# Even layer: the first group's heads normed and rotated during the third chunk of the QKV product, and the band mask added by f32r products

## The diff under test

The norming of all tiles and the rotation of the first group's latent tiles go ahead of the copies of the third chunk, on ScalarE and VectorE. The second group's latent tile 0 is rotated by GpSimd, tile 1 by VectorE with a scratch area of its own. TensorE turns the first group right after the third chunk, then computes six of the eight slots of modulation part 1, turns the second group, and computes the last two slots. The banks of the turns and the split of their copies between ScalarE and VectorE change. The identity and the band are copied once to an f32r tile, and the mask products read that.

```diff
@@ -50,6 +50,8 @@
 
 
 EVEN_BANKS = [(0, 1, 4, 5), (2, 3, 6, 7)]
+
+TURN_BANKS = (2, 3, 6, 0, 1, 5, 4, 2, 3, 6)
 ODD_BANKS = [(0, 1, 2, 7), (0, 1, 2, 7), (3, 4, 5, 6), (0, 1, 2, 7), (3, 4, 5, 6), (0, 1, 2, 7)]
...
@@ -210,6 +212,7 @@
                 qk_t = sb("qk_t", [P, 10, N], F32, s)
                 mod_row = sb("mod_row", [P, N], F32, s)
                 cond = sb("cond", [P, KD, COND], F32, s)
+                band = sb("band", [P, 3 * P], F32R, s)
             with ExitStack() as s:
                 f_gate = sb("f_gate", [P, 2, D], F32, s)
                 f_tmp = sb("f_tmp", [P, 2, D], F32, s)
@@ -336,8 +339,8 @@
             return p[b][i] if isinstance(p, list) else p[:, b, i, :]
 
 
-        rot_a, rot_b = (qk_t[:, 3 * g:3 * g + 3, :].rearrange("p a b -> p (a b)")[:, 0:4 * 320].rearrange(
-            "p (m h c) -> p m h c", m=4, c=32) for g in range(2))
+        rot_a, rot_b, rot_c = (qk_t[:].rearrange("p a b -> p (a b)")[:, i:i + 4 * 320].rearrange(
+            "p (m h c) -> p m h c", m=4, c=32) for i in (0, 5 * N, 5 * N + 4 * 320))
 
         def rotate(eng, chain, t, g, rot):
 
@@ -572,12 +575,9 @@
 
             pool.wait_ge(const_loaded, 16)
 
-            pool.wait_ge(gemms[0]["act"], 6)
-            pool.wait_ge(gemms[0]["dve"], 6)
             pool.wait_ge(qk["ssq"], 1)
-            for t in range(LAT_TILES):
-                rotate(pool, chain, t, 1, rot_b).then_inc(qk["pool"], 1)
-                pool.wait_ge(qk["pool"], t + 1)
+            pool.wait_ge(gemms[0]["act"], 5)
+            rotate(pool, chain, 0, 1, rot_b).then_inc(qk["pool"], 1)
             pool.memset(rpb_sb[:], 0.0).then_inc(st["pool"], 1)
             pool.wait_ge(st["pool"], 4)
             pool.wait_ge(mixed, 1)
@@ -752,20 +752,26 @@
                         ins = act.activation(dst, src, ACT.Copy)
                     ins.then_inc(gemms[0]["act"], 1)
                 split_to(WIN0_S + 2 * n + 4)
-
-            act.wait_ge(gemms[0]["dve"], 6)
-            act.wait_ge(gemms[0]["act"], 6)
-            for t in range(TILES):
-                act.activation(qk_t[:, 2 * t:2 * t + 2, :].rearrange("p a b -> p (a b)")[:, 0:QK_E], qkv[:, t, 0:QK_E],
-                               ACT.Square).then_inc(qk["sq"], 1)
-            act.wait_ge(qk["ssq"], 1)
-            act.activation(qk_root(), qk_ssq(), ACT.Sqrt, scale=1.0 / DH, bias=eps[:, 0:1]).then_inc(qk["root"], 1)
+                if n == 1:
+                    act.wait_ge(gemms[0]["dve"], 4)
+                    act.wait_ge(gemms[0]["act"], 4)
+                    for t in range(TILES):
+                        act.activation(qk_t[:, 2 * t:2 * t + 2, :].rearrange("p a b -> p (a b)")[:, 0:QK_E], qkv[:, t, 0:QK_E],
+                                       ACT.Square).then_inc(qk["sq"], 1)
+                    act.wait_ge(qk["ssq"], 1)
+                    act.activation(qk_root(), qk_ssq(), ACT.Sqrt, scale=1.0 / DH, bias=eps[:, 0:1]).then_inc(qk["root"], 1)
+                    load_table(ACT.Exp)
+
+            def turned_copy(i):
+                act.wait_ge(qk["t"], i + 1)
+                act.activation(qk_t[:, i, :], ps[:, TURN_BANKS[i], :], ACT.Copy,
+                               scale=SCALE if i % 5 < 4 else 1.0).then_inc(qk["act"], 1)
+
+            for i in range(5):
+                turned_copy(i)
+            turned_copy(6)
+            turned_copy(8)
             mod_copy(1, 7)
-            load_table(ACT.Exp)
-            for i in range(0, 10, 2):
-                act.wait_ge(qk["t"], i + 1)
-                act.activation(qk_t[:, i, :], ps[:, 1 + i % 6, :], ACT.Copy,
-                               scale=SCALE if i % 5 < 4 else 1.0).then_inc(qk["act"], 1)
             attention_act(act, attns[0], even_plan, qkv_p, qkv_pt, mod_copy, split_to, load_bias,
                           lambda: gate(gates[0], f_gate, (0, 1), (2, 0)))
@@ -1108,6 +1114,33 @@
             by_pair = sink_row[:].rearrange("p (i c) -> p c i", i=2)
             chain.add(dve.tensor_copy(sink[:].rearrange("p (c i) -> p c i", i=2), by_pair))
             chain.add(dve.tensor_scalar(neg_sink[:].rearrange("p (c i) -> p c i", i=2), by_pair, -1.0, None, ALU.mult))
+            dve.tensor_copy(band[:], const[:, C_IDENT:C_WIN + 2 * P]).then_inc(st["vec"], 1)
+
+            def normed_heads():
+                for t in range(TILES):
+                    dve.wait_ge(qk["sq"], t + 1)
+                    sq = qk_t[:, 2 * t:2 * t + 2, :].rearrange("p a b -> p (a b)")[:, 0:QK_E]
+                    ins = dve.tensor_reduce(qk_ssq()[:, 10 * t:10 * t + 10], sq.rearrange("p (h d) -> p h d", d=DH), AX_X, ALU.add)
+                ins.then_inc(qk["ssq"], 1)
+                dve.wait_ge(qk["root"], 1)
+                qk_inv = qk_t[:, 9, 128:168]
+                chain.add(dve.reciprocal(qk_inv, qk_root()))
+                for t in range(TILES):
+                    v = qkv[:, t, 0:QK_E].rearrange("p (h d) -> p h d", d=DH)
+                    chain.wait()
+                    chain.add(dve.tensor_tensor(v, v, qk_inv[:, 10 * t:10 * t + 10].unsqueeze(2).to_broadcast([P, 10, DH]), ALU.mult))
+                    chain.wait()
+                    for i, (h0, h1) in enumerate(((0, 8), (8, 10))):
+                        gain = qk_gain[:, i, :].unsqueeze(1).to_broadcast([P, h1 - h0, DH])
+                        ins = dve.tensor_tensor(v[:, h0:h1], v[:, h0:h1], gain, ALU.mult)
+                        if i == 0 or t < LAT_TILES:
+                            chain.add(ins)
+                        else:
+                            ins.then_inc(qk["ready"], 1)
+
+                    chain.wait()
+                    if t < LAT_TILES:
+                        rotate(dve, chain, t, 0, rot_a).then_inc(qk["ready"], 1)
 
             for n in range(3):
                 split_to(WIN0_S + 2 * n + 3)
@@ -1116,39 +1149,20 @@
                     for dst, src in qkv_parts(n, t):
                         ins = dve.tensor_copy(dst, src)
                     ins.then_inc(gemms[0]["dve"], 1)
+                if n == 1:
+                    dve.wait_ge(gemms[0]["act"], 4)
+                    dve.wait_ge(gemms[0]["dve"], 4)
+                    normed_heads()
                 split_to(WIN0_S + 2 * n + 4)
 
             dve.wait_ge(gemms[0]["act"], 6)
-            dve.wait_ge(gemms[0]["dve"], 6)
-            for t in range(TILES):
...
-            dve.wait_ge(gemms[0]["dve"], 6)
-            for t in range(TILES):
-                dve.wait_ge(qk["sq"], t + 1)
...
-                if t < LAT_TILES:
-                    rotate(dve, chain, t, 0, rot_a).then_inc(qk["ready"], 1)
+            chain.wait()
+            rotate(dve, chain, 1, 1, rot_c).then_inc(qk["ready"], 1)
+            for i in (5, 7, 9):
+                dve.wait_ge(qk["t"], i + 1)
+                dve.tensor_scalar(qk_t[:, i, :], ps[:, TURN_BANKS[i], :], SCALE if i % 5 < 4 else 1.0, None,
+                                  ALU.mult).then_inc(qk["dve"], 1)
             mod_take(1, 7)
-            for i in range(1, 10, 2):
-                dve.wait_ge(qk["t"], i + 1)
-                dve.tensor_scalar(qk_t[:, i, :], ps[:, 1 + i % 6, :], SCALE if i % 5 < 4 else 1.0, None,
-                                  ALU.mult).then_inc(qk["dve"], 1)
             attention(attns[0], even_plan, qkv_p, qkv_pt)
             dve.wait_ge(mods["taken"], len(MOD_PARTS))
             coefficients(1, 0)
@@ -1511,8 +1525,9 @@
                             ins = pe.matmul(out, o_q[rows, h // 2, t * P:(t + 1) * P], o_k[rows, h // 2, :], start=True, stop=True)
                     if masked:
                         c0 = (1 - t) * P
+                        pe.wait_ge(st["vec"], 3)
                         for i in range(2):
-                            ins = pe.matmul(ps[:, 2 * (at % 2) + i, c0:c0 + P], ident, const[:, C_WIN + t * P:C_WIN + (t + 1) * P],
+                            ins = pe.matmul(ps[:, 2 * (at % 2) + i, c0:c0 + P], band[:, 0:P], band[:, (t + 1) * P:(t + 2) * P],
                                             start=False, stop=True)
                     ins.then_inc(s["s"], 1)
 
@@ -1609,22 +1624,35 @@
                     pe.wait_ge(gemms[0]["dve"], 2 * (n - 1))
 
             project(WIN0_S, 3, range(TILES), lambda n, t: EVEN_BANKS[n % 2][t], banks_free0, norms[0]["lo"])
-            pe.wait_ge(gemms[0]["dve"], 4)
-            mod_rows(1, 7, range(KD))
-            mod_turn(1, 7)
-
-            pe.wait_ge(qk["ready"], TILES)
-            pe.wait_ge(qk["pool"], LAT_TILES)
-            for i in range(10):
+
+            def turn_heads(i):
                 g, c = i // 5, i % 5
-                if i >= 6:
-                    pe.wait_ge(qk["dve"] if i % 2 else qk["act"], (i - 6) // 2 + 1)
                 for t in range(TILES):
                     src = qkv[:, t, GROUP_E * g + P * c:GROUP_E * g + P * (c + 1)]
-                    ins = pe.transpose(ps[:, 1 + i % 6, t * P:(t + 1) * P], src, ident)
+                    ins = pe.transpose(ps[:, TURN_BANKS[i], t * P:(t + 1) * P], src, ident)
```

(24 more changed lines are left out.)

## What the kernel has to compute

```python
def even_mixer(h_lat, h_ctx, last, *, w_in, w_out, g_q, g_k, sink, cos, sin):
    def project(h):
        qa, ka, va, qb, kb, vb = jnp.split(h @ w_in, splits, axis=-1)   # 512,128,128, 512,128,128
        return (rms_norm(heads(qa, A_Q_HEADS), g_q), rms_norm(heads(ka, A_KV_HEADS), g_k), heads(va, A_KV_HEADS),
                heads(qb, B_Q_HEADS), heads(kb, B_KV_HEADS), heads(vb, B_KV_HEADS))
    qa, ka, va, qb, kb, vb = project(h_lat)
    cqa, cka, cva, cqb, ckb, cvb = project(h_ctx)
    qa, ka, qb, kb = (apply_rope(t, cos, sin) for t in (qa, ka, qb, kb))
    o_a = global_gqa_latent(...)      # group a: softmax over all keys
    o_b = window_gqa_latent(...)      # group b: |key - query| <= 128 among the latent keys, a sink in the softmax
    ...
```

## Where the time went without the edit

| | before |
|---|---|
| time, median of 3 runs | 2003.79 us (2002.93 to 2004.69) |
| profiled execution | 2002.3 us, span 2000.6 us |
| TensorE matmul busy | 1838.0 us (92%) |
| VectorE busy | 1343.2 us (67%) |
| ScalarE busy | 1095.8 us (55%) |
| GpSimd busy | 87.6 us (4%) |
| mean granted TensorE clock | 0.963 |
| HBM traffic over the span | 268 GB/s |

### One profiled run, no edit

One profiled execution on the slowest core, in us unless ns is written; L12 is line 12 of the kernel. 1 busy time (PEld: TensorE's weight loads), 2 busy tenths in 40 slices (PEclk: granted clock), 3 DMA queues, 4 the chain that ended last, 5 costly groups with the idle time before them and its releaser, 6 DMA issues.

```text
span 2000.6 us, 25731 instructions
## 1 busy us (share of the span) xinstructions
PE 1838.0 (92%) x9252; PEld 1466.2 (73%) x9252; DVE 1343.2 (67%) x1127; ACT 1095.8 (55%) x1031; POOL 87.6 (4%) x121
## 2 busy tenths in 40 slices
PE   3869989999999999977679999999999999999994
PEld 1745657788778888846558888888888888888883
DVE  1545554644474455254558988888898888888885
ACT  2214453443454343244347777777777777777773
POOL 2020002100000000021000000000000000000000
PEclk8889999999999999998789999999999999999997
DMA  9544695955555544331359999999999999999993
GB/s 350 187 179 168 238 293 184 295 182 185 182 168 186 184 155 147 95 90 27 109 213 393 365 391 375 378 379 371 384 363 392 376 374 380 363 391 361 384 373 125
DMA packets 262080, 536.86 MB, mean 268 GB/s; under 512 B 34208, under 2 KB 79440, under 8 KB 262016
## 3 DMA queue, kind: packets, MB, share of 16 engines
q1 hardware_dynamic: 236144, 502.85, 70.1%
q0 software_dynamic: 8464, 28.96, 4.4%
q10 hardware_dynamic: 17408, 4.20, 1.0%
HBM read 512.34 MB, written 23.59 MB: 268 GB/s over the span
## 4 chain that ended last, share of the span: by engine, by line
PE 86%; DVE 5%; ACT 3%; issue 2%; DMA 2%; SPq 0%; ACTq 0%; POOL 0%; POOLq 0%; DVEq 0%
PE ps L1337 25%; PE ps L1339 25%; PE ps L1338 25%; PE ps L1526 2%; PE ps L1545 2%; PE ps L1355 1%; PE ps L1739 1%; PE ps L1506 1%; DMA raw<-in_e_w_mod 1%; ACT whi L633 1%; DVE neg_max L1040 1%; PE ps L1560 1%; DVE wlo L903 1%; PE ps L1511 0%; PE ps L1449 0%
## 5 line engine op out<-in xcount | busy, mean ns | idle before, releaser
L903 DVE TENSOR_TENSOR wlo<-raw,whi 128x2048 fp32r<-128x2048 f32 x428 | 978.8, 2291 | 321.9 <-ACT whi L633 321.3
L633 ACT ACTIVATE whi<-raw 128x2048 fp32r<-128x2048 f32 x428 | 819.3, 1917 | 391.4 <-PE ps L1339 385.6
L1337 PE MATMUL ps<-whi,hh 128*128 128x512 f32 x1504 | 596.2, 396 | 18.5 <-DVE hl L965 7.5
L1339 PE MATMUL ps<-wlo,hh 128*128 128x512 f32 x1504 | 589.4, 392 | 0.0
L1338 PE MATMUL ps<-whi,hl 128*128 128x512 f32 x1504 | 588.3, 391 | 0.0
L1337 PEld LDWEIGHTS ps<-whi,hh 128*128 128x128 f32 x1504 | 284.6, 189 | 76.5 <-issue 16.3
L1339 PEld LDWEIGHTS ps<-wlo,hh 128*128 128x128 f32 x1504 | 284.1, 189 | 60.2
L1338 PEld LDWEIGHTS ps<-whi,hl 128*128 128x128 f32 x1504 | 284.8, 189 | 57.0
L1337 PE MATMUL ps<-whi,m_hth 128*128 128x512 f32 x448 | 177.1, 395 | 1.9 <-DVE m_htl L1287 1.9
L1339 PE MATMUL ps<-wlo,m_hth 128*128 128x512 f32 x448 | 177.3, 396 | 0.0
L1338 PE MATMUL ps<-whi,m_htl 128*128 128x512 f32 x448 | 177.0, 395 | 0.0
(11 more groups left out here) (214 smaller groups left out, 1490.9 us busy)
## 6 DMA issues: line engine op xcount, KB each, us to landing
raw<-in_o_w_gate SPq DMA_DIRECT2D x224, 512.0 KB, 5.3
raw<-in_o_w_up SPq DMA_DIRECT2D x224, 512.0 KB, 5.8
raw<-in_o_w_down SPq DMA_DIRECT2D x224, 512.0 KB, 5.2
raw<-in_e_w_mod SPq DMA_DIRECT2D x48, 512.0 KB, 9.4
raw<-in_o_w_mod SPq DMA_DIRECT2D x48, 512.0 KB, 6.3
raw<-in_e_w_gate SPq DMA_DIRECT2D x44, 512.0 KB, 4.0
raw<-in_e_w_up SPq DMA_DIRECT2D x44, 512.0 KB, 4.9
raw<-in_e_w_down SPq DMA_DIRECT2D x44, 512.0 KB, 4.3
```

The lines of the kernel that those rows point to most:

```text
L633: act.activation(whi[:, n % SPLIT, :], raw[:, s % RAW, :], ACT.Copy).then_inc(hi_ready, 1)
L903: dve.tensor_tensor(wlo[:, n % SPLIT, :], raw[:, s % RAW, :], whi[:, n % SPLIT, :].bitcast(F32), ALU.subtract).then_inc(lo_ready, 1)
L1337: pe.matmul(out, lh, rh, start=start, stop=False)
L1339: return pe.matmul(out, lh, rl, start=False, stop=stop)
```

## Timing with the edit

Change in run time: -1.1%.

The changed kernel takes 1982.57 us (median of four runs, 1976.89 to 1985.33) against 2003.36 us for the kernel before: 20.8 us less, ratio 0.9892 (95% interval 0.9869 to 0.9915). On the chip of the experiments it was 1981.7 against 2001.88 us, 20.2 us less, ratio 0.9904 (0.9887 to 0.9922).

What follows compares the result with a forecast made beforehand. TensorE was taken as the engine on the path, held up by norming and rotation. Scores 16 to 17 us earlier plus 2 to 3 us from the masks, band copy under 0.5: about 19 us saved, 1985.0 us, range 1981.5 to 1991.0.

Steps and rivals of the forecast that it cites:

- heads which start only after the last chunk set the length of this stretch: Third product's end to first scores, 32.6 us: TensorE's 12.51 us wait is norming and rotation, started only after the last chunk.
- the heads take 17 to 18 us without GpSimd beside them: First group's heads under the third chunk: 17 to 18 us alone, fitting under 21.2 us with some 3 us over.
- 16 to 17 us are saved: Stretch before the attention: scores start at 141 to 142 us instead of 157.87, saving 16 to 17 us.
- the turns: TensorE after the third product: five turns before and five after the six-slot modulation rows, 3.2 us each time.
- the last weight slot of the modulation rows: Modulation rows before the scores: slots freed about 3.3 us later, so the second lands at about 137.6 us, not 134.3.
- the mask gives back 2 to 3 us: Mask products, 0.64 us for four records, eight times: single-pass products should give back 2 to 3 us.
- The copy of the band: Copy of the band for the mask products: costs under half a microsecond.
- what follows shifts whole: After the stretch and mask products: what follows is TensorE's own work and shifts whole.
- the strongest way to a slower kernel: Attention: clock 0.84 instead of 1.00 without the pause, 24 us more over 125 us, kernel 2009 us; slower given 0.03.

## Afterwards

### Why the prediction was right in its mechanism and missed some sizes

The main cause of the 20.8 us is that the norming and rotation of the first group's heads no longer stand between the QKV product and the scores. They are VectorE's work for the most part, and TensorE had waited for them with nothing to do from 138.1 to 150.6 us. Run under the third chunk they took 16.8 us of a time in which VectorE had 0.99 us of work. With this work put back behind the third chunk, and the modulation rows ahead of the turns as before, but all the rest kept, the kernel took 1996.9 us, 15.2 us more than the changed kernel on the same chip, and the pause of TensorE came back with 10.2 us. The order of the modulation rows belongs to the place, and what it is worth by itself is not shown.

- That heads which start only after the last chunk set the length of this stretch: right. The stretch from the end of the third chunk to the first scores fell from 32.6 to 13.6 us.
- That the heads take 17 to 18 us without GpSimd beside them and fit under the chunk with some 3 us over: right, slightly long. They took 16.8 us, and VectorE then idled 3.62 us. The same four rotation products took 1.70 us alone, and 3.94 to 4.28 us beside GpSimd.
- That 16 to 17 us are saved, with scores starting at 141 to 142 us: too small. They started at 138.81 us, 19.1 us earlier. The terms that were mis-sized are the turns (TensorE's transposes of the heads), priced at 3.2 us for each half from a row in which the granted clock was 0.74, and the last weight slot of the modulation rows, forecast to land at 137.6 us. With no pause ahead of them the turns ran at a clock of 1.00 and took 2.40 and 2.37 us, 1.6 us less in sum, and the product of that slot started at 136.37 us. That slot's rows and their turn also sped up: in the kernel before they took 1.94 and 1.12 us at a granted clock of 0.50, here 1.11 and 0.66 us at 1.00, 1.3 us less in sum. From a slot that lands at 137.6 us, scores at 141 to 142 us come out only with these old durations. The forecast carried them over, though TensorE's idle times in the old stretch had come with a lower clock. The turn of the last slot in the timeline of the kernel before (start us, us, engine, line, operation, count, idle before and releaser):

```profile
136.99 1.12 PE L1363 MATMUL ps<-const,mod_row 128*128 128x128 f32 x4 [0.72 <-ACT mod_row L646]
```

- That the mask gives back 2 to 3 us: right at the low end. With the mask alone the attention was 1.98 us shorter, eight pairs at 0.37 instead of 0.64 us in the chain. In the first trace of the changed kernel only 0.43 us of it was left. The copy of the band took 0.35 us, long before the attention.
- That what follows shifts whole: right. From the last turn of modulation rows in the attention to the end it took 1719.42 us before and 1719.31 after.
- That the chip might grant less clock in the attention once the pause was gone, named as the strongest way to a slower kernel (24 us more at 0.84 over the 125 us of the attention): it happened in small. In one of two traces of the changed kernel the granted clock was 0.66 for 4.4 us at the opening of the attention, and the attention took 1.58 us more than in the other trace; it did not last.

That the total came close, 18.8 us forecast and 20.8 measured, is in part luck: in the first trace the stretch to the scores gave over 2 us more than forecast and the attention about 2 us less, and the two misses nearly cancel.

The parts add up. The place of the heads is worth 15.2 us, and with the heads put back 5.0 us of the gain stayed: 20.2 us on that chip. In the trace with the heads put back the stretch from the third chunk to the scores is 3.8 us shorter than in the kernel before (32.6 to 28.8 us, by less rotation on GpSimd beside the heads), and the attention 2.0 us shorter, by the mask. That makes 5.8 us, against 5.2 us between the two spans; the other 0.6 us was lost in unchanged code. What the fall of the clock cost in single runs of the changed kernel is already taken off in the 15.2 us.

### What to carry to other kernels

Look for the earliest time at which an epilogue's data are complete, not for the end of the product that makes them: here the first group's columns were ready a whole chunk early, and the engine that had to work on them was idle. When a pause of TensorE is taken away, price the work around it at the full clock: here 40 turns took 6.38 us behind the pause and 4.77 us without it. And where the chain names a DMA, look at how long the engine really stood idle: here it was 0.1 us in one trace and 0.5 us in the other, so by these figures an earlier load alone would gain no more than that.

### What the runs showed of the hardware

VectorE and GpSimd slow each other where both work on two operands in SBUF. Four rotation products took VectorE 1.70 us alone and 3.94 us beside GpSimd, whose four took 4.16 us over nearly the same time. GpSimd's first of these, which began before VectorE's, took 0.88 us, and the later ones about 1.1 us each; VectorE's come to about 1.0 us each, as if the two took turns. The Trainium skill's page "SBUF — State Buffer", section "SBUF: two separate sides", says that the two share a port pair that one instruction holds for its whole length while the other is blocked. The trace agrees with it in that VectorE's product takes more than twice its 0.43 us alone, about as long as GpSimd's beside it.

A fall of the granted clock can come in one execution and not in the next. In the two traces of the changed kernel TensorE was busy 1.92 of 3.80 us and 2.06 of 4.00 us from the first scores to the end of the first exponentials, at a clock of 1.00 both times; behind it the clock was 0.66 in one and 1.00 in the other. It also fell (0.56) with the heads moved and the old masks, so the fall does not need the new masks. In the kernel before, with the mask alone, and with the heads put back, the attention opened with the same sort of gap (1.99 of 4.0 us busy before the change) and no fall was seen. The kernels differ there in one more thing: with the heads moved, loads kept the DMA engines busy through this opening (a share of 1.01 to 1.02 in all three traces), and in the three other kernels the share was 0.00. With only three traces of kernels with moved heads, two with the fall and one without, what decides it stays open.
